# Two shift slabs summed on VectorE, nine products of ones on TensorE, retention keys in one tile per head

## The edit

Three parts. The shift slabs of tiles 5 and 7 are summed by VectorE in the way of the scale's slabs (the host leaves them unturned), and TensorE no longer does products for them; `ada_turn` and the waits of the loads follow the new list. Nine fp32 products of a 128 x 128 tile of ones stand behind TensorE's first two shift groups; their bank is overwritten by the first slab. The rotated keys and queries lie in one tile per head, so that a score is one product per 128 keys and the state's part is one product per direction; the padded query tile and its memset are gone, and the rotation writes its sums by halves of the partitions.

```diff
+SUMMED_SHIFTS = (5, 7)
+SUMMED = [_m for _m in range(2 * KT) if _m % 2 == 0 or _m // 2 in SUMMED_SHIFTS] + list(range(2 * KT, N_MOD * KT))
+SHIFTS = [_k for _k in range(KT) if _k not in SUMMED_SHIFTS]
...
+        def idle_products_pe(pe, bank, count):
+
+            for _ in range(count):
+                pe.matmul(bank[:, 0:P], ones[:], ones[:], start=True, stop=True)
+
         def first_slabs_pe(pe):
 
             shift_pe(pe, 0)
             shift_pe(pe, 1)
+            idle_products_pe(pe, acc_of(ORDER[0]), 9)
             for step in range(KT):
...
-                if step + 2 < KT:
+                if step + 2 in SHIFTS:
                     shift_pe(pe, step + 2)
...
         def load_ada(sp, m):
             if m >= 4:
-                if m - 4 < 2 * KT and m % 2:
-                    sp.wait_ge(shift_done, (m - 4) // 2 + 1)
+                if m - 4 not in SUMMED:
+                    sp.wait_ge(shift_done, SHIFTS.index((m - 4) // 2) + 1)
...
-            dve.wait_ge(shift_done, k + 1)
-            dve.tensor_tensor(col(SH1, k), shift_at(k), small["ada_b"][:, KT + k:KT + k + 1], ALU.add).then_inc(mod_done, 1)
+            if k in SHIFTS:
+                dve.wait_ge(shift_done, SHIFTS.index(k) + 1)
+            summed = shift_at(k) if k in SHIFTS else ada_sum[:, KT + k:KT + k + 1]
+            dve.tensor_tensor(col(SH1, k), summed, small["ada_b"][:, KT + k:KT + k + 1], ALU.add).then_inc(mod_done, 1)
...
-                dve.tensor_tensor(k_rot[:, a, :], turn[:, 0, :], turn[:, 1, :], op).then_inc(ret_k, 1)
-                dve.wait_ge(ret_k, m + 1)
+                for e in range(2):
+                    dve.tensor_tensor(k_rot[halves(part), 2 * pair + e, :], turn[halves(e), 0, :], turn[halves(e), 1, :], op).then_inc(ret_k, 1)
+                dve.wait_ge(ret_k, 2 * m + 2)
...
-                for h in range(RET_HEADS):
-                    dve.wait_ge(ret_erow, RET_HEADS * w + h + 1)
-                    row = e_row[:, RET_HEADS * w + h:RET_HEADS * w + h + 1, :].to_broadcast([P, 2, P])
-                    dve.tensor_tensor(rq_dec[:, w, h], q_pad[:, h], row, ALU.mult).then_inc(ret_qdec, 1)
+                dve.wait_ge(ret_erow, RET_HEADS * (w + 1))
+                dve.tensor_tensor(rq_dec[:, w], q_head[:], e_row[:, RET_HEADS * w:RET_HEADS * (w + 1), :], ALU.mult).then_inc(ret_qdec, 1)
...
-                    for part in range(2):
-                        done = pe.matmul(bank[:, e * BW + c * P:e * BW + (c + 1) * P], k_rot[:, 2 * n + part, c * P:(c + 1) * P],
-                                         q_pad[:, h, part, :], start=(part == 0), stop=(part == 1))
+                    done = pe.matmul(bank[:, e * BW + c * P:e * BW + (c + 1) * P], k_rot[:, h, c * P:(c + 1) * P],
+                                     q_head[:, h, :], start=True, stop=True)
...
-                for h in range(RET_HEADS):
-                    at = RET_HEADS * w + h
-                    done = dve.tensor_scalar(rk_tok[:, w, h, :].rearrange("p (n i) -> p n i", n=2), tok[:, h // 2, :, h % 2, :],
-                                             k_decay[:, at:at + 1], None, ALU.mult)
+                decay = k_decay[:, RET_HEADS * w:RET_HEADS * (w + 1)].unsqueeze(2).to_broadcast([P, RET_HEADS, P])
+                done = dve.tensor_tensor(rk_tok[:, w], mix_of("rkT")[:, 0:4 * P].rearrange("p (h n) -> p h n", h=RET_HEADS), decay, ALU.mult)
...
                 for w in range(2):
-                    for part in range(2):
-                        done = pe.matmul(bank[:, cols], rq_dec[:, w, h, part, :], s_ret[:, w, h // 2, part, :],
-                                         start=False, stop=(w == 1 and part == 1))
+                    done = pe.matmul(bank[:, cols], rq_dec[:, w, h, :], s_ret[:, w, h, :], start=False, stop=(w == 1))
...
             for k in range(2, KT):
                 ada_dve(dve, 2 * k)
                 first_h_dve(dve, k - 1)
+                if k in SUMMED_SHIFTS:
+                    ada_dve(dve, 2 * k + 1)
                 split_dve(dve, min(k, FIRST) - 1)
...
-                    dve.memset(q_pad[:], 0.0).then_inc(ret_set, 1)
```

More of the change, by code:

```diff
@@ L255, in build @@
         q_raw = sb("ret_qraw", [P, 4, P], F32, early)
-        q_pad = sb("ret_qpad", [P, RET_HEADS, 2, P], F32, early)
+        q_head = sb("ret_qhead", [P, RET_HEADS, P], F32, early)
         cos, sin = sb("cos", [P, T], F32, early), sb("sin", [P, T], F32, early)
@@ L261, in build @@
         late = ExitStack()
-        rk_tok, s_ret = sb("ret_ktok", [P, 2, RET_HEADS, P], F32, late), sb("ret_sin", [P, 2, 2, 2, RET_DV], F32, late)
+        rk_tok, s_ret = sb("ret_ktok", [P, 2, RET_HEADS, P], F32, late), sb("ret_sin", [P, 2, RET_HEADS, RET_DV], F32, late)
         last = ExitStack()
         k_rot, d_mat = sb("ret_krot", [P, 4, T], F32, last), sb("ret_d", [P, RET_HEADS, T], F32, last)
-        rq_dec = sb("ret_qdec", [P, 2, RET_HEADS, 2, P], F32, last)
+        rq_dec = sb("ret_qdec", [P, 2, RET_HEADS, P], F32, last)
         v_ret = sb("ret_v", [P, NT, D_MODEL], F32, last)
@@ L316, in build @@
         ret_qdec, ret_exp, ret_near, ret_d = sem("ret_qdec"), sem("ret_exp"), sem("ret_near"), sem("ret_d")
-        ret_set, ret_osq, ret_oss, ret_oln = sem("ret_set"), sem("ret_osq"), sem("ret_oss"), sem("ret_oln")
+        ret_osq, ret_oss, ret_oln = sem("ret_osq"), sem("ret_oss"), sem("ret_oln")
         ret_rstd, ret_o, ret_out, or_hi_done = sem("ret_rstd"), sem("ret_o"), sem("ret_out"), sem("or_hi_done")
@@ L516, in ada_turn @@
         def ada_turn(m):
-            return m // 2 if m < 2 * KT else m - KT
+            return SUMMED.index(m)
         def load_ada(sp, m):
             if m >= 4:
-                if m - 4 < 2 * KT and m % 2:
-                    sp.wait_ge(shift_done, (m - 4) // 2 + 1)
+                if m - 4 not in SUMMED:
+                    sp.wait_ge(shift_done, SHIFTS.index((m - 4) // 2) + 1)
                 else:
@@ L575, in first_mod_dve @@
             dve.wait_ge(mod_done, 1)
-            dve.wait_ge(ada_read, k + 1)
+            dve.wait_ge(ada_read, ada_turn(2 * k + (k in SUMMED_SHIFTS)) + 1)
             dve.scalar_tensor_tensor(out=col(SC1, k), in0=ada_sum[:, k:k + 1], scalar=small["ada_b"][:, k:k + 1], in1=small["norm_w"][:, k:k + 1],
                                      op0=ALU.add, op1=ALU.mult).then_inc(mod_done, 1)
-            dve.wait_ge(shift_done, k + 1)
-            dve.tensor_tensor(col(SH1, k), shift_at(k), small["ada_b"][:, KT + k:KT + k + 1], ALU.add).then_inc(mod_done, 1)
+            if k in SHIFTS:
+                dve.wait_ge(shift_done, SHIFTS.index(k) + 1)
+            summed = shift_at(k) if k in SHIFTS else ada_sum[:, KT + k:KT + k + 1]
+            dve.tensor_tensor(col(SH1, k), summed, small["ada_b"][:, KT + k:KT + k + 1], ALU.add).then_inc(mod_done, 1)
         def small_dve(dve):
@@ L1173, in ret_tables_act @@
             act.dma_start(row_pos[:].rearrange("p w t -> p (w t)"), d["row_pos"].to_broadcast([P, 2 * P])).then_inc(ret_in, 16)
-            act.dma_start(s_ret[:].rearrange("p w a b n -> p (w a b n)"), d["s_ret"]).then_inc(s_ret_in, 16)
+            act.dma_start(s_ret[:].rearrange("p w h n -> p (w h n)"), d["s_ret"]).then_inc(s_ret_in, 16)
         def ret_turn_k(dve, pair):
             first, second = 2 * pair, 2 * pair + 1
-            for n, (a, b, op) in enumerate(((first, second, ALU.subtract), (second, first, ALU.add))):
-                m = 2 * pair + n
+            for part, (a, b, op) in enumerate(((first, second, ALU.subtract), (second, first, ALU.add))):
+                m = 2 * pair + part
                 acc_read(dve, ("rk", a))
@@ L1191, in ret_turn_q @@
             mix_read(dve, "rqT")
-            dve.wait_ge(ret_set, 1)
             raw4 = q_raw[:].rearrange("p (a n) t -> p a n t", n=2)
-            out4 = q_pad[:].rearrange("p (a e) n t -> p a e n t", e=2)
+            out4 = q_head[:].rearrange("p (a e) t -> p a e t", e=2)
             c2, s2 = (tile[:, 0:P].unsqueeze(1).to_broadcast([P, 2, P]) for tile in (cos, sin))
             t0, t1 = (turn[:, n, 0:2 * P].rearrange("p (a t) -> p a t", a=2) for n in range(2))
[L1197 to L1200, removed]
+            for part, op in enumerate((ALU.subtract, ALU.add)):
+                dve.tensor_tensor(t0, raw4[:, :, part, :], c2, ALU.mult).then_inc(ret_turn, 1)
+                dve.tensor_tensor(t1, raw4[:, :, 1 - part, :], s2, ALU.mult).then_inc(ret_turn, 1)
+                dve.wait_ge(ret_turn, 2 * part + 2)
                 for e in range(2):
-                    dve.tensor_tensor(out4[halves(e), :, e, n, :], t0[halves(e)], t1[halves(e)], op).then_inc(ret_q, 1)
-                dve.wait_ge(ret_q, 2 * n + 2)
+                    dve.tensor_tensor(out4[halves(part), :, e, :], t0[halves(e)], t1[halves(e)], op).then_inc(ret_q, 1)
+                dve.wait_ge(ret_q, 2 * part + 2)
         def ret_rows_act(act):
@@ L1236, in ret_scores_pe @@
         def ret_scores_pe(pe, n):
-            pe.wait_ge(ret_k, 2 * n + 2)
```

(17 more changed lines are left out.)

## The computation

```python
def modulate(x, shift, scale):
    return x * (1.0 + scale) + shift

mod = silu(c) @ ada_w + ada_b                  # nine parts of 1024; sh1 and sc1 are the first two
h = modulate(rms_norm(x, nw[0]), sh1, sc1)     # feeds the first feed-forward
x = x + 0.5 * g1 * swiglu(h, ffn1_w13, ffn1_w2)
...
# retention, 4 heads, key width 128, value width 256, in each of two directions
rq, rk = rope_2d(rq), rope_2d(rk)              # x1*cos - x2*sin, x2*cos + x1*sin
scores = einsum('bihd,bjhd->bhij', qc, kc) * dmat
o = einsum('bhij,bjhe->bihe', scores, vc) + einsum('bihd,bhde->bihe', qc * q_dec, s)
s = c_dec * s + einsum('bjhd,bjhe->bhde', kc * k_dec, vc)
```

## Where the time went without the edit

| what | value |
|---|---|
| time, median of 3 runs | 908.56 us |
| profiled execution: its time, its span | 908.22 us, 906.4 us |
| spans of the 8 cores | 901.6 to 906.4 us |
| TensorE matmul busy (PE) | 847.2 us, 93% |
| VectorE busy (DVE) | 622.0 us, 69% |
| ScalarE busy (ACT) | 342.1 us, 38% |
| chain that ended last | PE 80%, DVE 11%, ACT 4%, issue 2%, DMA 2% |

### Profiler output for the unedited kernel

How to read it: one execution, slowest core, us unless ns; L and a number is a source line. 1 busy time by engine, 2 the same in 40 slices (tenths; PEclk the granted TensorE clock), 3 DMA queues, 4 the chain that set the end, 5 groups by cost and what they waited for, 6 DMA issues and landing times.

```text
span 906.4 us, 10597 instructions; the slowest of 8 cores (901.6 to 906.4 us)
## 1 busy us (share of the span) xinstructions
PE 847.2 (93%) x4009; PEld 703.6 (78%) x4009; DVE 622.0 (69%) x911; ACT 342.1 (38%) x470; POOL 82.7 (9%) x78
## 2 busy tenths in 40 slices
PE   4999999999999999998798999997999998889995
PEld 1888888888888888886687889876888886668884
DVE  3749757655655665368599556688649828979995
ACT  3231111001110001114555445556656347568882
POOL 0203222111111121120000000000000000000000
PEclk9599999999999999999899999998999999989999
DMA  8969855555555553332652424546346299989990
GB/s 239 265 190 319 289 187 187 180 191 186 186 191 205 198 183 142 107 112 69 211 186 80 138 98 159 209 125 200 116 142 205 89 271 345 282 285 324 335 315 23
DMA packets 49635, 176.04 MB, mean 194 GB/s; under 512 B 6288, under 2 KB 6576, under 8 KB 49456
## 3 DMA queue, kind: packets, MB, share of 16 engines
q1 hardware_dynamic: 48144, 170.77, 57.3%
q10 hardware_dynamic: 1440, 4.59, 1.4%
HBM read 172.70 MB, written 2.64 MB: 193 GB/s over the span
## 4 chain that ended last, share of the span: by engine, by line
PE 80%; DVE 11%; ACT 4%; issue 2%; DMA 2%; SPq 0%; POOL 0%; DVEq 0%; ACTq 0%; POOLq 0%
PE acc L443 44%; PE acc L475 8%; PE acc L491 8%; DVE w_lo L371 4%; PE mix L1429 3%; PE acc L427 3%; PE mix L475 3%; PE mix L565 1%; DMA c_col<-c_col_dram 1%; ACT w_hi L359 1%; PE mix L1012 1%; PE mix L1028 1%; PE acc L456 1%; DMA raw<-w_dram 1%; PE mix L499 1%
## 5 line engine op out<-in xcount | busy, mean ns | idle before, releaser
L371 DVE TENSOR_TENSOR w_lo<-raw,w_hi 128x1024 fp32r<-128x1024 f32 x183 | 223.1, 1234 | 86.8 <-ACT w_hi L359 54.3
L443 PE MATMUL acc<-h_hi,w_hi 128*128 128x512 f32 (+1 forms) x480 | 181.6, 378 | 6.5 <-DVE w_lo L371 6.4
L443 PE MATMUL acc<-h_lo,w_hi 128*128 128x512 f32 (+1 forms) x480 | 180.8, 377 | 0.0
L443 PE MATMUL acc<-h_hi,w_lo 128*128 128x512 f32 (+1 forms) x480 | 180.8, 377 | 0.0
L359 ACT ACTIVATE w_hi<-raw 128x1024 fp32r<-128x1024 f32 x109 | 113.5, 1055 | 38.2 <-DMA raw<-w_dram 18.9
L349 POOL TENSOR_SCALAR w_hi<-raw 128x1024 fp32r<-128x1024 f32 x74 | 82.5, 1114 | 330.0 <-PE acc L443 244.9
L443 PEld LDWEIGHTS acc<-h_hi,w_hi 128*128 128x128 f32 x480 | 91.3, 190 | 23.7 <-DVE w_lo L371 7.4
L443 PEld LDWEIGHTS acc<-h_hi,w_lo 128*128 128x128 f32 x480 | 91.2, 190 | 16.4
L443 PEld LDWEIGHTS acc<-h_lo,w_hi 128*128 128x128 f32 x480 | 91.3, 190 | 16.1
L535 DVE CUSTOM_DVE_ANT_0 dump<-ada_raw,c_row 128x1024 f32<-128x1024 f32 x64 | 93.0, 1453 | 1.0 <-DMA ada_raw<-ada_dram 1.0
L371 DVE TENSOR_TENSOR w_lo<-raw_late,w_hi 128x1024 fp32r<-128x1024 f32 x55 | 66.4, 1224 | 10.7 <-ACT w_hi L359 10.4
(11 more groups left out here) (310 smaller groups left out, 1349.6 us busy)
## 6 DMA issues: line engine op xcount, KB each, us to landing
raw<-w_dram SPq DMA_DIRECT2D x183, 512.0 KB, 5.5
ada_raw<-ada_dram SPq DMA_DIRECT2D x72, 512.0 KB, 5.0
raw_late<-w_dram SPq DMA_DIRECT2D x55, 512.0 KB, 10.4
x<-x_dram SPq DMA_DIRECT2D x4, 512.0 KB, 8.9
mod_rows<-mod_rows_dram SPq DMA_DIRECT2D x4, 512.0 KB, 7.2
hg_sin<-s_hg_dram SPq DMA_DIRECT2D x2, 512.0 KB, 6.2
out_hg_dram<-hg_attout ACTq DMA_DIRECT2D x2, 512.0 KB, 3.0
ret_sin<-s_ret_dram ACTq DMA_DIRECT2D x1, 1024.0 KB, 13.5
```

What stands on the lines that cost most here:

```text
L371: dve.tensor_tensor(w_lo[:, n % SLOTS, :], raw_of(n), w_hi[:, n % SLOTS, :].bitcast(F32), ALU.subtract).then_inc(lo_split, 1)
L443: done = pe.matmul(acc_of(key_)[:, 0:2 * P] if near else acc_of(key_), w[:, n % SLOTS, at * P:(at + 1) * P], r[:, k, :].rearrange("p (c t) ...
```

## Timing with the edit

Faster: a run takes 0.67% less time than it did.

The kernel now takes 904.08 us (median of 22 executions; before 908.51 us over 22). The ratio is 0.9933, 95% interval 0.9910 to 0.9955: 6.1 us faster, where 13.6 us were forecast. Two averages are to be held beside each other. Over 16 executions of the change the slowest core took 901.0 us and the mean of the eight cores was 894.1 us. For the kernel before, the times by core are on record for executions beside the experiments: over 19 of them the slowest core took 907.1 us and the mean was 903.8 us (a second set, of 16, gives 906.5 and 902.9 us). So the mean core gained 9.7 us (8.8 by the second set) and the core that sets the time 6.1 us (5.5).

The account below looks back on a forecast made before the run. TensorE's order was taken to set the time in both places. First stage 3.4 - 1.8 + 6 = 7.6 us plus retention 6 us, together 13.6 us off 908.6, gave 895 us, range 888 to 903.

Parts of the forecast that it names:

- the clock as one event: First stage: nine products and first step make some 5 us dense work, so the clock rises near 31 us (0.65).
- the whole first stage: First stage: shift groups, products' overrun and earlier clock sum as 3.4 - 1.8 + 6 = 7.6 us saved.
- That cost: First stage: nine products start in the 2.08 us pause ahead of 28.37 us and overrun it by about 1.8 us.
- The two sums on VectorE: First stage: two shift groups leave TensorE, giving 3.4 us; VectorE takes both sums into idle time.
- its clock term: First stage: work up to 45.58 us takes 7 us less, VectorE's chain may hold back one or two; 6 us counted.
- The retention: Retention: half of both groups goes, some 3.7 us of scores and 3.6 us of state; 6 us kept.
- VectorE's share: Retention: VectorE's extra half sums are about paid for by fewer multiplications.
- The later stages: Behind the retention: they keep most of its saving, 6 us, since their loads start when the mixer ends.
- The rival: First stage: products delay first step 1.8 us, clock stays low, VectorE's longer order costs more; about 911 us, no own chance.

Follow-up runs that it names:

- the first stage alone: Kernel before plus tiles 5 and 7 summed on VectorE and nine products of ones, retention as before: ratio 0.9976, 2.2 us faster.
- the retention alone: Whole change without slabs summed on VectorE and without products of ones, against the kernel before: ratio 0.9979, 1.9 us faster.

## Afterwards

### Why the prediction was only partly right

**The main cause.** The device time is that of the slowest of eight cores, and the change moved apart cores that had been nearly alike. Averaged over executions the mean core fell by 9.7 us, from 903.8 to 894.1, but the slowest stood 3.3 us above that mean before and stands 6.9 us above it now (by a second set of executions of the kernel before, 8.8 us and 3.6). Of the 7.5 us that are missing from the 13.6 forecast, 3.6 us lie in this spread and 3.9 us are missing on the mean core too, most of them in the first stage. Each part alone shows both: the first stage alone gained 3.9 us on the mean core (7.6 were forecast) and 2.4 us on the slowest, the retention alone 4.8 us (6 were forecast) and 2.2 us. The prediction did its sum on one core, the slowest of the profile before, as if all eight would do the same.

**The step that failed: the clock as one event.** The prediction had nine dummy products followed by the first step as some 5 us of dense work, put the clock's rise near 31 us with a chance of 0.65, and took 7.6 us for the whole first stage. Three of eight cores did just that and kept the clock: they ended the stage at 59.3 to 61.5 us, against a mean of 68.0 before. Of the others, one rose only at 47.3 us and ended at 71.6 us, later than any core before, and set the time; three rose early and fell back within the next 8 us or less, and two of these and two more fell again in the last step. The mean is 64.3 us: a gain of 3.7, not 7.6. The core that the sum was done on also had more to gain than most: its clock had risen at 46 us before, on the mean core at 42.4 us and on four cores at 37.4 to 40.6 us. With the products taken out of the change the time was 0.9984 of the old one, with them 0.9933, so they carry most of what the first stage gives.

A second profile of the change, on another chip, had all eight clocks up by 34 us and the stage done at 62.0 us on the mean core, and still the slowest of the six cores that can be compared there took 900.1 us on average, 5.5 us under the kernel before. So a clock that comes early on every core does not by itself bring the forecast time; the spread between the cores remains.

**Where the products stand.** The prediction let them start in the pause that the slowest core had, and overrun it by 1.8 us. That cost was not met: the first step began at 28.9 us on the mean core in both profiles. On the core whose clock rose at 47.3 us the shift group ahead of them ran partly at full clock, so that they began at 24.07 us and were over 1.53 us before the first weights were ready. In three profiles (the change, the change with the modulation rows loaded later, and the first stage alone) the slowest core was the one with the longest such pause, 0.87 to 1.53 us, and its clock rose between 45.7 and 47.4 us. In the change's second profile no core paused, and all eight were at full clock by 34 us with the same nine products. But a pause need not bring a late start: with all shift groups back on TensorE one core paused 0.98 us, and with fourteen products three cores paused 0.6 to 0.9 us, and all four began the first step at full clock and lost it between 31.9 and 37 us. With fourteen products no clock rose past 43 us, and on the six cores that could be compared the slowest was not faster than with nine beside them (899.5 and 900.1 us). So the pause and the late rise came together in three profiles; that the pause causes it is not shown, and what decides between an early rise, a late one and an early one that is lost stays open.

The Trainium skill, "TensorE: Matmul & The Clock Gate", section "HAM oscillation — how this bites in real kernels", describes waits between bursts of matmuls that send TensorE back to its lower clock, so that each next burst starts slow. The trace agrees on four of the eight cores: on core 1, behind the 2.39 us wait ahead of the last step, most of the products took 0.63 us in place of 0.39. On the other four it does not: core 3 waited 2.53 us there and its products kept to 0.39 us.

**The two sums on VectorE.** The prediction took 3.4 us for two shift groups less on TensorE, let VectorE do the sums in idle time, and set one or two us of its clock term aside for VectorE's chain. The chain held TensorE up for 1.4 to 2.7 us on all eight cores, ahead of the last step, where TensorE had not waited before, and on four of them a low clock came on top. With tile 7's sum back on TensorE the wait vanished on all cores, and the ratio was 0.9907, the best of the study, with an interval (0.9872 to 0.9941) that overlaps the change's. So one of the two groups was about given back. That the sum for tile 5 was the useful one fits this, but is not shown: with both sums back on TensorE there is one execution only, of 906.6 us.

**The retention.** Here the mechanism was right, and the term was mis-sized: 6 us kept of 7.3 us of TensorE's records. The stretch from the first use of the rotated keys to the second output projection shrank by 5.3 us on the mean core (61.4 to 56.1), and with the retention alone the kernel's time shrank by 1.9 us (ratio 0.9979). VectorE's share came out as said: on core 1 2.7 us more for the keys by halves and 2.4 us less for the multiplications. The later stages kept what the stretch gained (143.0 us from its end to the kernel's, before and now). What the prediction overlooked lies inside the stretch: TensorE had been just slow enough to hide the loads. It now meets a late eviction of a gate by ScalarE (0.3 to 2.6 us, no wait before) and, on some cores, a later output of the retention (a wait of 3.2 to 4.0 us on three cores and 2.3 us on the others; before, 3.5 us on one core). Behind both stand transfers: VectorE waits up to 4.6 us for the rope tables (3.0 before), and ScalarE waited 6.2 us on the slowest core for a weight slab that is queued behind 2 MB of modulation rows. ScalarE's wait is not new, 2.1 to 9.2 us before, but it had held TensorE up on one core only. With those rows moved behind later slabs TensorE's wait for the retention's output was 2.3 us on all eight cores, which shows that link; the time did not move by more than its interval. The gate's wait stayed (up to 2.6 us), and its link to the rope tables is argued, not shown.

**Pairs of cores.** Whether a core gets the retention's saving goes with when its partner comes. In the change's profile the core of each pair (0 and 1, 2 and 3, 4 and 5, 6 and 7) that came there first took 54.4 to 54.6 us, the second 56.5 to 58.2 us, and the same 256 KB table landed in 2.7 to 2.9 us on the first core and 3.7 to 5.1 us on the second. Of 29 pairs in eight profiles with the new retention, the first core took 54.4 to 55.4 us in 27; in the other two, 0.2 and 0.8 us apart, both cores took 58 to 60 us. Over 16 executions of the change the spans within a pair are 7.3 us apart on average (3.2 before) and run against each other, with a correlation of -0.62 (-0.34 before) once each execution's mean is taken off. With the old retention, the first stage changed, the stretch took 60.6 to 61.1 us on every core, so nothing of this was to be seen in it. I read it as bandwidth shared by the pair; no run here had one core of a pair idle, so that is argued from the pattern and not shown. One kernel speaks against a simple rule: with the sums back on TensorE all cores took 60.6 to 64.3 us there, although the partners were 3.2 to 3.8 us apart; the table took 3.1 to 3.5 us there even on the first cores, and why is open. The Trainium skill, "HBM Reference", section "Specifications (TRN2)", says that the two cores of a memory domain share its bandwidth; the pattern by pairs agrees with it.

**The rival.** The prediction's way to a slower time was that the products push the first step back by 1.8 us while the clock stays low. One half of it, the clock, was met on one core: it stayed low until 47.3 us in place of 40.6, and the first stage ended 4.7 us later there (66.9 to 71.6). The other half was not: the first step of that core began about where it had before (29.80 and 29.69 us).

### What to carry to other kernels

Where the time is that of the slowest of several cores, do the sum for each core's row and ask what the change does to their spread: a step that depends on the clock's state can come out well on some cores and badly on others. Before work is moved off a saturated engine, look at what arrives just in time for it now; the first load or eviction behind it can become the new limit. A sum moved to another engine should be tried one tile at a time: here the sum for the last tile brought a wait on every core, and the one for tile 5 did not.

### What the runs showed of the hardware that was not expected

- The same nine products left TensorE at full clock by 34 us on all eight cores in one profile, and low until 46 to 47 us on one core in three others, although that core had no idle time from its first step on. An early full clock was no guarantee either: three cores fell back between 32 and 43 us in the change's profile.
- The granted clock of a stretch can read 1.00 on cores whose products still take 0.63 us: core 5 of the change reads 1.00 for 25 to 30 us. There the duration of the single product told the clock.
- Two cores of a pair with the same program took 60 us each for the same stretch where they were 0.8 us apart; where one was 5.2 us ahead, it took 54.6 us. A 256 KB load landed in 2.7 us on the core ahead and in 5.1 us on its partner.
